# Moving 24 gate projections out of the merge stage into two attention stages of a hybrid decoder layer, with narrow matmuls issued in turn to different array columns

**Profile.** How to read it: one execution, slowest core, us unless ns; L and a number is a source line. 1 busy time by engine, 2 the same in 40 slices (tenths; PEclk the granted TensorE clock), 3 DMA queues, 4 the chain that set the end, 5 groups by cost and what they waited for, 6 DMA issues and landing times. The chain is left out here.

```text
span 2983.6 us, 38303 instructions
## 1 busy us (share of the span) xinstructions
PE 2694.4 (90%) x14870; PEld 2323.5 (78%) x14870; DVE 1056.0 (35%) x1910; ACT 900.9 (30%) x1814; POOL 180.5 (6%) x358
## 2 busy tenths in 40 slices
PE   5979999997987896996879899979799999999994
PEld 4879999997974563322579899968699999999993
DVE  5234334333324450000014023333454444444445
ACT  4334444443344550000023222222322222222222
POOL 1001111110100000002200000001100000000001
PEclk7989999999998998997679999989899999999997
DMA  4065546512143208555446322222201111111113
GB/s 161 25 224 190 162 145 213 167 53 79 42 131 74 61 7 302 182 191 144 120 138 216 125 88 88 92 91 90 77 36 44 49 48 43 42 42 42 42 42 132
DMA packets 134833, 316.41 MB, mean 106 GB/s; under 512 B 29090, under 2 KB 72386, under 8 KB 131698
## 3 DMA queue, kind: packets, MB, share of 16 engines
q1 hardware_dynamic: 111954, 285.59, 28.6%
q10 hardware_dynamic: 19392, 23.34, 2.5%
q0 software_dynamic: 3360, 5.71, 0.6%
HBM read 264.55 MB, written 104.84 MB: 124 GB/s over the span
## 5 line engine op out<-in xcount | busy, mean ns | idle before, releaser
L85 PE MATMUL ffn_ps<-mix_hi,ffn_w_hi 128*128 128x384 f32 (+1 forms) x1056 | 348.0, 330 | 9.8 <-DVE ffn_w_lo L119 9.8
L87 PE MATMUL ffn_ps<-mix_hi,ffn_w_lo 128*128 128x384 f32 (+1 forms) x1056 | 347.7, 329 | 0.0
L86 PE MATMUL ffn_ps<-mix_lo,ffn_w_hi 128*128 128x384 f32 (+1 forms) x1056 | 347.7, 329 | 0.0
L85 PE MATMUL win_ps<-h_hT_hi,win_w_hi 128*128 128x384 f32 (+1 forms) x864 | 290.0, 336 | 15.1 <-DVE win_w_lo L119 15.1
L87 PE MATMUL win_ps<-h_hT_hi,win_w_lo 128*128 128x384 f32 (+1 forms) x864 | 283.0, 328 | 0.0
L86 PE MATMUL win_ps<-h_hT_lo,win_w_hi 128*128 128x384 f32 (+1 forms) x864 | 282.8, 327 | 0.0
L85 PEld LDWEIGHTS ffn_ps<-mix_hi,ffn_w_hi 128*128 128x128 f32 x1056 | 198.8, 188 | 10.9 <-DVE ffn_w_lo L119 9.9
L2349 DVE TENSOR_TENSOR x_acc<-ffn_ps,x_acc 128x512 f32<-128x512 f32 (+1 forms) x198 | 136.6, 690 | 189.3 <-PE ffn_ps L2215 189.3
L86 PEld LDWEIGHTS ffn_ps<-mix_lo,ffn_w_hi 128*128 128x128 f32 x1056 | 198.8, 188 | 0.4
L87 PEld LDWEIGHTS ffn_ps<-mix_hi,ffn_w_lo 128*128 128x128 f32 x1056 | 198.7, 188 | 0.0
L85 PE MATMUL mrg_ps<-h_hT_hi,mrg_w_hi 128*128 128x384 f32 (+1 forms) x576 | 189.0, 328 | 10.8 <-DVE mrg_w_lo L119 10.8
(11 more groups left out here) (321 smaller groups left out, 4974.4 us busy)
## 6 DMA issues: line engine op xcount, KB each, us to landing
ffn_w_raw<-in_w_ffn SPq DMA_DIRECT2D x68, 512.0 KB, 3.5
win_w_raw<-in_w_swa SPq DMA_DIRECT2D x36, 512.0 KB, 4.4
sa_kc<-in_k_smp SPq DMA_DIRECT2D x16, 1024.0 KB, 8.7
sl_page<-in_pool SPq DMA_DIRECT2D x64, 256.0 KB, 3.0
out_s_swa<-in_cache SPq DMA_DIRECT2D x8, 2016.0 KB, 11.1
bT_scr<-br_st ACTq DMA_DIRECT2D x24, 544.0 KB, 2.7
mrg_b<-bT_scr SPq DMA_DIRECT2D x24, 544.0 KB, 3.7
sa_vc<-in_v_smp SPq DMA_DIRECT2D x8, 1536.0 KB, 6.4
```

Of the source, the lines that this page charges most:

```text
L85: pe.matmul(out, w_hi, x_hi, start=start, stop=False)
L86: pe.matmul(out, w_hi, x_lo, start=False, stop=False)
L87: return pe.matmul(out, w_lo, x_hi, start=False, stop=stop)
```

**Old kernel.**

- median of 3 runs: 2990.12 us
- the profiled execution, its own time: 2985.32 us
- its span from first to last instruction: 2983.6 us (1.7 us lie around it)
- TensorE busy: 2694.4 us of the span
- VectorE, ScalarE, GpSimd busy: 1056.0, 900.9, 180.5 us
- mean granted TensorE clock: 0.94 of 2.4 GHz
- moved by DMA: 316.4 MB, 106 GB/s over the span

**Task.**

```python
p = h @ w_in
gates = p[..., o4:].reshape(B, T, 3, D_MODEL)

def mla_prompt(...):      # latent attention of the prompt, 8 heads of 64+32 channels, causal
def dilated_sample(...):  # sample attention over cached windows of 128+512+512 keys, 4 heads of 128
def memory_attention(...) # the sample's over 256 memory tokens
def mla_sample(...):      # latent attention of the sample over 8 pages of 128 rows for each sequence

g = jax.nn.sigmoid(gates.astype(jnp.float32)).astype(o_a.dtype)
m = (g[:, :, 0] * (o_a.reshape(B, T, -1) @ w_o_a)
     + g[:, :, 1] * (o_b.reshape(B, T, -1) @ w_o_b)
     + g[:, :, 2] * (o_m.reshape(B, T, -1) @ w_o_m))
return m @ w_out
```

**Modification.** A new class `Gates` holds a weight ring, one PSUM bank and a buffer. It computes a gate chunk in three units of 24 matmuls; ScalarE copies a unit out (`keep`), VectorE prepares the weights of two chunks further (`rest`), GpSimd stores the unit to DRAM (`store`).

- 12 chunks go into `latent_attention` (36 units between its scores and its turns), 12 into `sample_attention` (36 units between its key and value slots). `merge` is gone.
- `latent_attention` is unrolled. It takes the two heads of a pair in turn for each t, and its values for both heads together, alternating between array columns 0 to 63 and 64 to 127.
- `sample_attention` takes its cache in 24 slots of up to 2 MB, each with all 4 sequences of a half, and alternates the four groups of 32 array columns in scores and values. Turned blocks have one PSUM bank in place of two. The 24 small output copies move from SP to GpSimd.
- `sample_latent` alternates two groups of 64 columns, groups matmuls of one depth together, and computes its values with the probabilities as weights and the page as the stream; the result is copied and transposed. Both sequences' buffers are released after both are done.
- `branch_outputs` becomes `branch_merge`: gates are loaded from DRAM and go through the sigmoid, VectorE multiplies them with the branch output straight from PSUM, and adds the branches up over the whole 8 x 1088 columns (`total`). A PSUM half is free when VectorE has multiplied (`prod_done`). The `lo` part of the sum is computed here too. The four small `stat` loads come later in SP's list.
- The clearing of semaphores moves to `latent_attention` and `branch_merge`.

```diff
+class Gates:
+    def unit(self, pe, u, hT_hi, hT_lo):
+        j, q = divmod(u, len(COL))
+        at, n = COL[q]
+        if q == 0:
+            self.ring.wait(pe, 0, j)
+        if u:
+            pe.wait_ge(self.read, u)
+        for k in range(KD):
+            w = slice(k * P, (k + 1) * P)
+            ins = mm3(pe, self.ps[:, self.bank, 0:n], self.ring.hi[:, j % self.ring.R, w], self.ring.lo[:, j % self.ring.R, w],
+                      hT_hi[:, k, at:at + n], hT_lo[:, k, at:at + n], k == 0, k == KD - 1)
+        ins.then_inc(self.done, 1)
+    def keep(self, act, u):
+        j, q = divmod(u, len(COL))
+        at, n = COL[q]
+        if j:
+            act.wait_ge(self.stored[q], 16 * j)
+        act.wait_ge(self.done, u + 1)
+        act.activation(self.st[:, at:at + n], self.ps[:, self.bank, 0:n], ACT.Copy).then_inc(self.read, 1)
+        if q == 0 and j + 2 < self.count:
+            self.ring.round_hi(act, 0, j + 2, True)
+    def rest(self, dve, u):
+        j, q = divmod(u, len(COL))
+        if q == 0 and j + 2 < self.count:
+            self.ring.rest_lo(dve, 0, j + 2)
...
+GATES_LATENT, GATES_SAMPLE = 12, 12
 def latent_attention(...)
+        ITS = [(pair, t, a) for pair in range(PAIRS) for t in range(PT_TILES) for a in range(2)]
...
+        for _, t, a in ITS:
+            DUE.append(DUE[-1] + (a == 1 or t == 0))
...
+                    for j in range(t + 1):
+                        for a in range(2):
+                            ins = pe.matmul(ps[a * VD:(a + 1) * VD, 6, 0:P], v[:, pair % 2, j, a * VD:(a + 1) * VD],
+                                            probT[:, (2 * x + a) % 4, j * P:(j + 1) * P], start=j == 0, stop=j == t)
...
+                for i, (pair, t, a) in enumerate(ITS):
+                    if i + 1 < NI:
+                        scores(i + 1)
+                    for u in range(DUE[i], DUE[i + 1]):
+                        gates.unit(pe, u, hT_hi, hT_lo)
+                    pe.wait_ge(s["p_done"], i + 1)
                     for q in range(t // 4 + 1):
+                        turn(i, q)
+                    if a == 0 and i:
+                        values(i // 2 - 1)
...
+                for i, (pair, t, a) in enumerate(ITS):          # ScalarE
+                    if i + 1 < NI:
+                        exps(i + 1)
+                    for u in range(DUE[i], DUE[i + 1]):
+                        gates.keep(act, u)
...
+                    if i + 1 < NI:                              # VectorE
+                        mask_max(i + 1)
+                    for u in range(DUE[i], DUE[i + 1]):
+                        gates.rest(dve, u)
 def sample_attention(...)
+        DUE = [min(UNITS_HERE, 2 + n * 17 // 12 + (n >= NK)) for n in range(LOADS)] + [UNITS_HERE]
...
+                    for h in range(H):
+                        for i in range(BH):
+                            keys = slot[:, x % RING, i, h * KSLOT:h * KSLOT + n]
+                            ins = pe.matmul(ps[32 * i:32 * i + 32, bank, at:at + n], qz[:, BH * half + i, g, h, :], keys,
+                                            start=h == 0, stop=h == H - 1)
...
+                for half in range(2):
+                    if half:
+                        pe.wait_ge(s["exp_done"], 1)
+                    for e in range(NK):
+                        scores(half, e)
+                        units(DUE[NK * half + e], DUE[NK * half + e + 1])
+                    new_scores(half)
 def sample_latent(...)
+                    for j in range(PAGES):
+                        for b in range(2):
+                            pe.matmul(ps[64 * b:64 * b + 64, 6, 0:KR], probT[:, j, 64 * b:64 * b + 64],
+                                      page[:, (2 * g + b) % 4, j, KR:2 * KR], start=j == 0, stop=False)
...
+                        pe.matmul(ps[64 * b:64 * b + 64, 6, 0:KR], probT[0:NSMP, PAGES, 64 * b:64 * b + 64], cn[:], start=False,
+                                  stop=True).then_inc(s["pg_used"], 1)
-def branch_outputs(nc, io):
+def branch_merge(nc, io, mT_hi, mT_lo, total, spent):
...
-                        pe.wait_ge(s["b_read"], i - 1)
+                        pe.wait_ge(s["prod_done"], i - 1)
...
+                    act.wait_ge(sig_in[i % 3], 16 * (i // 3 + 1))
+                    act.activation(sig[:, i % 3, :], sig[:, i % 3, :], ACT.Sigmoid).then_inc(s["sig_done"], 1)
...
+                def gated(br, c):
+                    i = KD * br + c
+                    dve.wait_ge(s["b_done"], i + 1)
+                    dve.wait_ge(s["sig_done"], i + 1)
...
+                    dve.tensor_tensor(apart(dst), wide(bank), apart(sig[:, i % 3, :]), ALU.mult)
+                    dve.tensor_tensor(dst[:, at:at + n], ps[:, bank + 2, 0:n], sig[:, i % 3, at:at + n], ALU.mult)\
+                        .then_inc(s["prod_done"], 1)
...
                 for br in range(BR):
                     for n in range(CH):
+                        for c in (2 * n, 2 * n + 1):
+                            gated(br, c)
+                            if br == BR - 1 and c:
+                                mix_rest(c - 1)
                         j = CH * br + n + 3
                         if j < BR * CH:
                             ring.rest_lo(dve, 0, j)
...
-def merge(nc, io, hT_hi, hT_lo, mT_hi, mT_lo):
```

More of the change, by code:

```diff
@@ L1159, in latent_attention @@
         PAIRS = HB // 2
+        ps = m.ps("ps", [P, 8, 512])
+        gates = Gates(m, io, ps, 7, 0, GATES_LATENT)
         ident = m.sb("ident", [P, P])
@@ L1481, in _ @@
                         turn(half, q)
-                    values(half)
+                    new_values(half)
+                    for e in range(NV):
+                        x = 2 * NK + NV * half + e
+                        values(half, e)
+                        units(DUE[x], DUE[x + 1])
                     turn_o(half)
@@ L1486, in _ @@
             def _(act):
+                for j in range(2):
+                    gates.ring.round_hi(act, 0, j, True)
                 for g in range(G):
@@ L1489, in _, with keeps @@
                         .then_inc(s["vnew_in"], 16)
+                def keeps(first, last):
+                    for u in range(first, last):
+                        gates.keep(act, u)
                 def exps(half):
@@ L1534, in _ @@
             def _(dve):
+                dve.sem_inc(gates.ring.ready, gates.ring.RAW)
                 dve.memset(qz[:], 0.0).then_inc(s["zeroed"], 1)
+                for j in range(2):
+                    gates.ring.rest_lo(dve, 0, j)
                 dve.wait_ge(s["zeroed"], 1)
@@ L1543, in _, with rests, softmax @@
                 ins.then_inc(s["spread"], 1)
-                for half in range(2):
+                def rests(first, last):
+                    for u in range(first, last):
+                        gates.rest(dve, u)
+                def softmax(half):
                     dve.wait_ge(s["s_done"], half + 1)
@@ new lines, in scores @@
+                    for k in range(KK):
+                        for b in range(2):
+                            pe.matmul(ps[rows[b], 2, 0:NSMP], ql[:, k, 2 * g + b], cnT[:, k, :], start=k == 0, stop=False)
+                    for c in range(PAGES // 4):
+                        for b in range(2):
+                            pe.matmul(ps[rows[b], c, :], qr[:, 2 * g + b], kr[:, sl[b], 4 * c:4 * c + 4, :], start=False, stop=True)
+                    for b in range(2):
+                        ins = pe.matmul(ps[rows[b], 2, 0:NSMP], qr[:, 2 * g + b], krn[:], start=False, stop=True)
```

646 lines of the change are left out of this document (330 added, 316 removed).

**Outcome.** Faster: a run takes 6.1% less time than it did.

The changed kernel takes **2808.0 us** (median of 4 runs, 2805.9 to 2810.3) against 2991.3 for the kernel before, timed beside it: a ratio of 0.939 with a 95% interval of 0.936 to 0.941, 183 us less. The forecast was 2785, with a range of 2735 to 2880. The profiled execution after took 2808.83 us, its span 2807.2.

A forecast was written before the change was run, and what follows sets the result against it. It took the stages from latent attention to merge as bound by TensorE, partly with narrow work, partly with waits. Terms -298.3+287.6-66-122-27+21 = -205 us, from 2990.1, gave 2785 us; range 2735 to 2880.

The forecast's parts named there:

- Gates moved, merge gone: Removing the merge stage saves 298.3 us; its 24 gate chunks add 287.6 us in latent and sample attention.
- Narrow matmuls side by side: Matmuls filling 32 or 64 of 128 array columns overlap: two groups at factor 2, four at factor 4.
- la, -66: Latent attention without its gates falls from 214 to 148 us, values of two heads running in pairs: -66 us.
- The uncovered waits of `rest`: Latent attention: VectorE waits for ScalarE's copy and rounding of new weights, delaying the next scaling; 12 us, bounds 0 and 30.
- sa, -122: Sample attention without its gates falls from 221 to 99 us, scores and values running four at once; DMA hidden.
- softmax gap 9 with the clock's return: Sample attention: softmax between the halves with no gate unit queued, 6 us, or 9 with the clock's return.
- sl, -27: Sample latent attention: matmuls run by two, but buffer refills of 22 us are waited for twice; -27 us, bounds -10 and -40.
- br, +21: Branch outputs: waits in VectorE's list stall TensorE, plus late loads and clock; +21 us, bounds 5 and 45.
- The two pauses: Branch outputs: TensorE stalls 7 us behind heads 1 and 2, and 9 us behind the third input's split.
- Serial narrow matmuls: Rival: fp32 records of different column groups queue up in latent, sample and sample latent attention; 2963 to 2980 us, chance 0.05.
- The clock at 0.67: Rival: broken-up gate units leave latent and sample attention at clock 0.67, costing 246 us more; 3031 us, chance 0.05.
- The in-order wait of GpSimd's copies: Rival: 24 small copies between gate stores in sample attention make `keep` and TensorE wait 10 us; 2830 to 2880, chance 0.04.

The follow-up runs named there:

- the two edits of sa: Changed kernel's sample attention: sequence outermost in scores and values, 2845.9 us; or all matmuls after a region's first four sent to the first 32 array columns, 2925.3 us.

**Why the prediction was right, and where it was off.**

**Gates moved, merge gone** (-298.3, +287.6): right, with the stages between sl and the output projection at -276.7 against -277.3.

**Narrow matmuls side by side**: right. Two and four groups run at 2 and 4; 117 us in sa hang on it and 19 in la's values. The evidence used for it, a score record that started before three new-key records, is what the rule of three waiting records gives for a long run, and says nothing of a factor 4; the factor was taken from it rightly, but with some luck.

**la, -66**: measured -57 within the stage (+86.9-143.8). The uncovered waits of `rest` are 11.2 us in 6 places against 12 forecast. The missing 9 us are mostly in scores and gate units. Counted from start to start, waits apart, these two take 215.4 us together (forecast 61 and 143.8, and 4 for start and end), values and turns 73.1 (65, and 6 for shape changes), and the waits are 12.4 (12): 6.6, 2.1 and 0.4 us over. What stretched scores and gate units was not isolated, and stays open.

**sa, -122**: this is the step that failed, in its size. Over TensorE's list from the first unit (252.9 us), against the terms of the sum. Without the prelude of 7 us, which lies ahead of the first unit, these come to 236.5; the forecast's "243 from its first unit" counts it wrongly:

| | forecast | after |
|---|---|---|
| scores | 18.9 | 22.3 |
| new-key scores | 10.7 | 3.0 |
| new values | 5.2 | 10.6 |
| cached values | 18.9 | 24.0 |
| turns with their waits | 10 | 9.0 |
| wait for the exponential | 9 | 4.3 |
| waits for ScalarE's copy of a unit | 8 | 12.6 |
| output turns with their wait | 6 | 6.2 |
| gate units, with shape changes | 143.8+6 | 158.4 |

The rest of the 252.9 are waits of 2.5 us. The new-key scores ran in fours too, 8 us better. What was underrated is the clock: "softmax gap 9 with the clock's return" priced one return to full clock, where 0.92 for the whole stage came out instead of over 0.95. Values, new values and scores are 14 us above their full-clock terms and the gate units 9. That the half clock behind the turns belongs to these short pieces with waits is shown by the units put between them: -24 us, of which some 9 are removed waits (5.4 in the turns, 3.7 at the exponential) and most of the rest is faster matmuls (the new values at 5.4 instead of 10.6, cached values 20.5 instead of 24.0, scores 20.9 instead of 22.3).

**sl, -27**: right (-28.5), and by its reason: 53.9 us of waiting for refills, gone to 12.9 with eight buffers.

**br, +21**: right in place and size (+23.1 within the stage). The two pauses are 6.2 and 8.7 us (7 and 9 forecast), and both went with the new order of VectorE's list, though one of 6.2 came elsewhere. For the late `stat` loads VectorE waits 7.2 us and TensorE behind it 1.7 (3 forecast). The clock has the rest: the matmuls take 150.3 us instead of 144.8, 5.5 more, where the forecast had 2.

**The rivals.** Serial narrow matmuls, 2963 to 2980: excluded by the trace and by the two edits of sa. The clock at 0.67: not reached, but it was the right place to look, since the 0.92 of sa is behind most of what is missing there. The in-order wait of GpSimd's copies: there, with 1.3 us on TensorE.

**What to carry to other kernels.**

Issue narrow matmuls so that no more than four records in a row (two plain fp32 matmuls) go to the same array columns; finer alternation brought nothing more here. Put independent dense work exactly where TensorE would otherwise do short pieces between waits: it fills the wait and keeps the full clock for what follows. And where a big block is moved into the waits of others, take the stage's own part and the block's as one sum, since neither has its price alone (143.8 us of gates cost 98 in la).

**What the runs showed of the hardware.**

- **Look-ahead across column groups.** A matmul record to another column group starts, ahead of earlier ones in program order, once no more than three records of the running group wait. Runs of 4, 6, 8, 16 and 2(t+1) records cost 1.0, 1.9, 2.3, 1.7 and 1.5 times the time of alternating ones. The Trainium skill, TensorE: Matmul & The Clock Gate, Part 3, has matmuls start strictly in program order. The trace does not agree: a score record starts at 1227.76 and a new-key record that the program has before it at 1227.81, in different column groups.
- **Four groups reach the factor four.** Starts of four records 0.007 us apart, then 0.43 to the next four, 1.92 us for 16 records of 512 columns. The Trainium skill, on the same page, gives 2.38x for three column tiles (M=32, N=512); four here show no such loss.
- **Small ones too.** 96 new-key records of 64 columns in 1.55 us, 0.016 each, against 0.056 in one group.
- **The clock after short work.** Behind four turns of 0.66 us with waits of about 0.7 between them, the granted clock was 0.50 (1.2 GHz) for some 10 us of matmuls and 0.72 over the 18 us around; with 4 us of dense matmuls in each gap the same values ran at full clock (1.00 from 1350 to 1450), though 6 us of those dense matmuls did not (0.50 from 1329 to 1335).
